# A gated-delta mixer: the state's products ahead of the next chunk's scores

## The edit

On three engines the step of the chunk before that uses the state moves in front of the next chunk's own step: on ScalarE the scaling of `q` times the state in front of the scaling of rows, on VectorE the subtraction that gives `u` in front of the triangles, on TensorE the two products with the state in front of the scores. No instruction is added or taken away.

```diff
@@ scalar
                 def chunk(c, C):
-                    rows_of(c, C)
                     if c:
                         of_state(c - 1, P)
+                    rows_of(c, C)
                     plain(c, C, "nt_mm", ...)
@@ vector
                 def chunk(c, C):
-                    triangles(c, C)
                     if c:
                         solved(c - 1, P)
+                    triangles(c, C)
                     diagonal(c, C)
@@ tensor
                 def chunk(c, C):
-                    scores(c, C)
                     if c:
                         on_state(c - 1, P)
+                    scores(c, C)
                     transposed(c, C)
                     square(c, C)
```

## The program it belongs to

```python
kk = einsum('bhid,bhjd->bhij', k, k)
a = where(strict, beta[:, None] * decay * kk, 0) + eye(c)
rhs = beta[..., None] * (v - exp(gcum)[..., None] * einsum('bhid,bhde->bhie', k, s0))
u = triangular_solve(a, rhs, lower=True, unit_diagonal=True)
qk = einsum('bhid,bhjd->bhij', q, k) * decay
o = exp(gcum)[..., None] * einsum('bhid,bhde->bhie', q, s0) + einsum('bhij,bhje->bhie', qk, u)
s_new = exp(g_last)[..., None] * s0 + einsum('bhid,bhie->bhde', k * exp(g_last - gcum)[..., None], u)
```

## The kernel as it stood

| | us |
|---|---|
| time, median of three (2339.8 to 2348.32) | 2344.25 |
| the profiled execution's time | 2342.18 |
| its span | 2340.5 |
| TensorE busy in the span | 2102.5 (90%) |
| VectorE busy | 1019.3 (44%) |
| ScalarE busy | 722.8 (31%) |
| scaling of a state product by ScalarE, first and last start | 644.9 and 909.2 |

### Profiler output for the unedited kernel

One profiled execution on the slowest core, in us unless ns is written; L12 is line 12 of the kernel. 1 busy time (PEld: TensorE's weight loads), 2 busy tenths in 40 slices (PEclk: granted clock), 3 DMA queues, 4 the chain that ended last, 5 costly groups with the idle time before them and its releaser, 6 DMA issues. The chain is left out here.

```text
span 2340.5 us, 29892 instructions
## 1 busy us (share of the span) xinstructions
PE 2102.5 (90%) x9770; PEld 1280.7 (55%) x9770; DVE 1019.3 (44%) x2405; ACT 722.8 (31%) x1694; POOL 460.4 (20%) x443
## 2 busy tenths in 40 slices
PE   6999899999878886888869999999999978998997
PEld 4554466655677775556633444554554435774343
DVE  1000000182566563899712121107788866662122
ACT  3121000031333333766610011115233336653110
POOL 1000000000233330111111112014377650002211
PEclk9999999999899996899979999999999989998999
DMA  8010112010000002110063466202400002104854
GB/s 278 18 63 30 58 36 72 13 40 1 5 10 6 10 10 78 57 56 19 1 200 125 130 188 218 92 15 65 163 9 18 27 25 87 48 10 160 276 171 163
DMA packets 126702, 178.50 MB, mean 76 GB/s; under 512 B 23672, under 2 KB 95672, under 8 KB 125136
## 3 DMA queue, kind: packets, MB, share of 16 engines
q1 hardware_dynamic: 96312, 130.08, 16.9%
q0 software_dynamic: 11024, 25.89, 3.5%
q10 hardware_dynamic: 19216, 20.69, 2.9%
HBM read 147.08 MB, written 29.61 MB: 75 GB/s over the span
## 5 line engine op out<-in xcount | busy, mean ns | idle before, releaser
L215 PE MATMUL banks<-fr_w,actT 128*128 128x512 f32 (+1 forms) x640 | 227.1, 517 | 0.0
L3648 POOL TENSOR_SCALAR ch_hits_last<-c_chosen_last,ch_cand 40x1024 f32<-40x1024 f32 (+1 forms) x62 | 178.1, 2881 | 119.3 <-DVE ch_cand L3748 76.9
L215 PEld LDWEIGHTS banks<-fr_w,actT 128*128 128x128 f32 x640 | 124.3, 195 | 101.7 <-issue 93.2
L3740 DVE TENSOR_SCALAR_CACHE_REDUCE ch_hits<-c_chosen,ch_cand 128x384 bf16<-128x384 f32 (+1 forms) x186 | 175.9, 946 | 6.6
L596 PE MATMUL banks<-actT 128*128 128x350 f32 (+1 forms) x576 | 170.8, 460 | 6.3 <-ACTq L606 6.3
L2522 PE MATMUL banks<-a_weights,actT 128*128 128x512 f32 x384 | 175.5, 606 | 0.0
L3668 PE MATMUL banks<-ptg_w,actT 128*128 128x512 f32 x384 | 165.0, 592 | 0.0
L596 PEld LDWEIGHTS banks<-actT 128*128 128x128 f32 x576 | 110.1, 191 | 66.6 <-ACTq L606 6.4
L2522 PEld LDWEIGHTS banks<-a_weights,actT 128*128 128x128 f32 x384 | 71.2, 192 | 96.6 <-issue 96.6
L1872 ACT ACTIVATE aa_prob<-aa_prob,aa_mx 128x128 f32<-128x128 f32 (+7 forms) x128 | 98.1, 767 | 82.8 <-DVE aa_mx L1970 68.4
L3668 PEld LDWEIGHTS banks<-ptg_w,actT 128*128 128x128 f32 x384 | 73.0, 190 | 91.6 <-issue 90.9
(11 more groups left out here) (535 smaller groups left out, 3656.5 us busy)
## 6 DMA issues: line engine op xcount, KB each, us to landing
tok_rows<-fr_stage SPq DMA_DIRECT2D x8, 1028.0 KB, 3.9
fr_w<-w_in_e_dram SPq DMA_DIRECT2D x8, 1024.0 KB, 21.8
a_pages<-cache_a_k_dram SPq DMA_DIRECT2D x58, 128.0 KB, 2.8
c_pages<-cache_c_k_dram SPq DMA_DIRECT2D x54, 128.0 KB, 3.9
c_pages<-cache_c_k_dram POOLq DMA_DIRECT2D x49, 128.0 KB, 4.3
actT<-w_in_e_dram SPq DMA_DIRECT2D x6, 1024.0 KB, 5.5
a_weights<-w_out_e_dram SPq DMA_DIRECT2D x3, 2048.0 KB, 12.7
a_pages<-cache_a_v_dram SPq DMA_DIRECT2D x48, 128.0 KB, 3.2
```

The lines of the kernel that those rows point to most:

```text
L215: last = nc.tensor.matmul(m.ps[:, j, 0:w_j.shape[-1]], m.actT[:, c, t * P:t * P + P], w_j[:, c, :], start=(c == 0), stop=(c == KC - 1))
L3648: nc.gpsimd.tensor_scalar(hits_last[:, a:b], x_last[0:r_last, a:b], cand[0:r_last, LAST_J:LAST_J + 1].bitcast(F32), None, ALU.is_ge)\
L3740: tile_steps.after(V.tensor_scalar(hits[0:r, 0:x.shape[-1]], x[0:r], cand[0:r, j:j + 1].bitcast(F32), None, ALU.is_ge, ALU.add, accum_out= ...
```

## Measured

The kernel now needs 0.72% more time.

The changed kernel takes 2361.38 us (median of five, 2360.14 to 2363.92), the kernel before 2345.61 us in the same series. The ratio is 1.0072, 95% interval 1.0057 to 1.0088: slower, by some 16 us.

The account below looks back on a forecast made before the run. Stages run one after another, and ScalarE ends last at each chunk border: rows 2.7 us later less 1.0 us regained is 1.7 us, at eight borders about 13 us, giving 2357 us, from 2350 to 2363.

Parts of the forecast that it names:

- The wait and the shift of the rows: Chunk border: TensorE idles some 0.95 us, then runs state products for 1.79 us; the first turned rows come 2.7 us later.
- The gain on ScalarE: Chunk border: ScalarE scales the state product (1.01 us) in the gap before the rows, leaving 1.7 us lost per border.
- VectorE's earlier subtraction shortens nothing: VectorE at the chunk border: the earlier subtraction gains nothing, since its result is used only after the squares.
- The size: Delta mixer's chunk borders: 1.7 us lost at each of eight, about 13 us; 2357 us in all, from 2350 to 2363.
- The other side: ScalarE at eight borders: rows begin as early as now, saving 1.0 us each, 2336 us; faster by over 0.3%: 0.04.

## Afterwards

### Why the prediction was right

**The main cause.** ScalarE ends last at the chunk border, and the change makes it end later. The next chunk's mask products and squares wait for its copy of N's transpose, which stands behind twelve row scalings that start 0.25 us apart. With the state's products in front of the scores, the turned rows reach ScalarE 2.80 us later, it wins back 1.0 us by scaling the state product in the meantime, and the copy comes 1.69 us later (the twelve scalings also run 0.1 us shorter). Two measurements show it. With the copy moved in front of the row scalings, and TensorE's new order kept, the changed kernel took 2343.30 us instead of 2361.38, the time of the kernel before (ratio 0.9998, 0.9988 to 1.0008). With TensorE's clock held up by spare matmuls in both kernels, the mixer took 290.21 us after and 276.00 before: 14.2 us of delay that the clock has no part in.

**The wait and the shift of the rows: right.** The prediction was an idle TensorE for 0.95 us at the border, because the state's products need copies that ScalarE has not finished, and rows that come 2.7 us later. The trace of the changed kernel has a wait of 0.94 us for the weight loads on ScalarE's last copy, 0.78 us for the matmuls behind them, and rows 2.80 us later.

**The gain on ScalarE: right.** 1.0 us back per border from scaling the state product early was predicted. With the new order on TensorE alone, and this scaling left behind the rows, the rows start as late as in the changed kernel, but the copy comes 1.01 us later still at the border measured. The time was 2369.79 us, 8.4 us more than the changed kernel, or 10.1 us when each is taken against the kernel before in its own series; eight times 1.0 us is 8.0.

**VectorE's earlier subtraction shortens nothing: the trace agrees.** It ends at 795.77 us, and the matmuls that use it start at 806.12, behind the squares. Its part of the change was not run by itself.

**The size: right, by a term short.** Predicted were 13 us from eight borders of 1.7 us, and 2357 us in all; measured were 2361.38 us, some 16 us more than before and inside the range of 2350 to 2363, near its upper end. At a held clock the term measured 14.2 us (1.65 us at the first border, 1.75 at each of six, 2.04 at the last). What the sum left out is the clock, and that the range still held the time is partly luck, since nothing in it was set aside for that. In the profiled kernel before, two of six full periods showed a granted clock of 0.95; in the profiled changed kernel, all six showed 0.95 or 0.91, with stretches at 0.50, which is 1.2 GHz, that begin in TensorE's first wait for the mask products, in the squares behind it or in the second wait. The first of these waits is 2.04 us instead of 1.78; that this is why the clock falls more often is argued and not shown. In the profiled pair the clock makes 6.9 us of the mixer's difference; by the medians, 15.8 us apart as they are and 14.0 us with the clock held by spare matmuls, it makes about 2 us. The two do not contradict each other. The kernel before ran at two levels: in one series of fifteen executions, six with a mean granted clock of 0.950 to 0.952 took 2340.38 to 2342.60 us, nine with 0.943 to 0.948 took 2343.86 to 2351.12. The profiled one is like the six, the median is one of the nine. The changed kernel was at 0.944 to 0.946 in all five executions, so against a typical execution of the kernel before the clock costs it little more. The Trainium skill, TensorE: Matmul & The Clock Gate (section "The HAM clock gate"), says that the throttled state is the default and that activity releases it, with only two levels. The trace agrees: in the changed kernel three stretches of 2 us in a row, almost wholly busy, show 0.50 and the next 0.95, and matmuls without any use brought every full period to 1.00.

**The other side.** The way to a faster kernel that was named, rows that begin as early as before with one scaling fewer behind them, did not come about: TensorE turns the rows only after the state's products, and they begin 2.80 us later.

### What to carry to other kernels

When a program order is permuted on several engines, follow the one engine that ends last at that point, and ask when its input arrives and what stands in its queue between that input and the result that the others wait for. A short copy that others wait for belongs in front of a long run of work that is needed later: that one move took back all that the permutation cost here (2361.38 to 2343.30 us). On the kernel before it was not tried. And where a matmul engine waits for a microsecond or two at a time, carry its clock as a second term of the sum, with the periods of the profile at either clock for its price, and look at the granted clock of several executions before taking one profile as typical.

### What the runs showed of the hardware

The clock fell after short waits. With 1.78 and 1.60 us of waiting around about 1 us of matmuls it fell in two of six periods; with 2.04 us in the first wait, and with 3.08 us when TensorE's order alone was changed, in all six. But with 0.48 and 1.60 us, the copy moved in front of the rows, it fell in three of six, so the length of the first wait does not decide alone, and which periods fall is not explained here. One fall costs 1.1 us in the kernel before (36.06 against 34.95 us) and 0.9 to 2.3 us in the changed one (37.60 to 39.04 against 36.71 us, its period with six spare matmuls in each wait).

Matmuls that do nothing paid for themselves: six in each wait made the kernel before faster by 0.16% (ratio 0.9984, 0.9974 to 0.9995). They made no execution faster than its best ones without them (2340.83 us against 2340.38); they kept all ten at a mean clock of 0.949 to 0.951, where nine of fifteen had been lower. Twelve in each wait did not pay (0.9999), since they pushed the squares back.
